# Moving the state-space input operands of a two-block transformer kernel from GpSimd to VectorE

### Which function is being tuned?

```python
def s5_mixer(xn, w_in, lam_re, lam_im, b_re, b_im, c_re, c_im, d_skip, log_dt, w_glu):
    u = (xn @ w_in).astype(f32)
    lam = lax.complex(lam_re, lam_im)
    dt = jnp.exp(log_dt)[:, None]
    a_bar = jnp.exp(lam * dt)                                  # 64 groups x 64 states
    b_bar = ((a_bar - 1.0) / lam)[..., None] * lax.complex(b_re, b_im)   # 64 x 64 x 16
    c_mat = lax.complex(c_re, c_im)
    ...
    def chunk_step(h0, u_t):
        bu = jnp.einsum('tbgh,gph->tbgp', u_t.astype(jnp.complex64), b_bar)
        a_cum, s = lax.associative_scan(binop, (a_elems, bu), axis=0)
        s = s + a_cum * h0[None]
        y = jnp.einsum('tbgp,ghp->tbgh', s, c_mat).real
        return s[-1], y
    ...
```

### What was edited?

The eight sets of input operands are made by VectorE instead of GpSimd, with the same six instructions each (128x448 elements). Each stands in VectorE's program one slot ahead of the slot in which TensorE transposes it. GpSimd keeps the powers, the scaled b_bar and the turn factors, which it now makes at its third step instead of its seventh.

```diff
-            def pool_s5_inputs(i):
-                if i == 0:
-                    pool.wait_ge(blocks, 4 * qk_chunks[0].nu)
-                if i >= 2:
-                    pool.wait_ge(*at_("aux_ready", prep.aux["p", i - 2, 1]))
-                s5_inputs("pool", pool, pool, i, s5_tmp_pool).then_inc(*by("s5_pset", prep.i, i))
-                pool.wait_ge(*at_("s5_pset", prep.i, i))
...
             pool_s5_powers()
-            pool_s5_inputs(0)
             for n in range(NUSED):
                 if n == 3:
-                    pool_s5_inputs(1)
-                    pool_s5_inputs(2)
-                    pool_s5_inputs(3)
-                if n == 7:
-                    for i in range(4, KT):
-                        pool_s5_inputs(i)
                     pool_s5_turns()
...
+            def dve_inputs(s, i):
+
+                if i == 0:
+                    dve.wait_ge(*at_("s5_bbar", 0))
+                if i >= 2:
+                    dve.wait_ge(*at_("aux_ready", s.aux["p", i - 2, 1]))
+                s5_inputs("dve", dve, V, i, s5_tmp_pool).then_inc(*by("s5_pset", s.i, i))
+                dve.wait_ge(*at_("s5_pset", s.i, i))
+
             def dve_prep(s, t):
+                if t + 1 in PREP_P:
+                    dve_inputs(s, PREP_P[t + 1])
                 if t not in PREP_Z:
                     return
                 i = PREP_Z[t]
```

### What did one profiled run look like?

How to read it: one execution, slowest core, us unless ns; L and a number is a source line. 1 busy time by engine, 2 the same in 40 slices (tenths; PEclk the granted TensorE clock), 3 DMA queues, 4 the chain that set the end, 5 groups by cost and what they waited for, 6 DMA issues and landing times.

```text
span 2253.0 us, 33467 instructions
## 1 busy us (share of the span) xinstructions
PE 2204.2 (98%) x12919; PEld 1847.6 (82%) x12919; DVE 1391.8 (62%) x2306; ACT 1106.1 (49%) x1927; POOL 415.3 (18%) x472
## 2 busy tenths in 40 slices
PE   7899999999999999999999999999999999999999
PEld 6787777788877777777877899998888768999987
DVE  6976565746645444454574488885444475888843
ACT  7545655533454545463433355563343583555532
POOL 7752032126202020210000011100024000111000
PEclk9999999999999999999999999999999999999999
DMA  7354212134332223224373377752322303877422
GB/s 222 125 171 133 75 57 93 39 112 149 106 115 73 87 66 102 67 80 167 123 238 110 112 180 184 180 131 84 113 94 94 131 2 103 197 184 182 124 99 77
DMA packets 216540, 269.42 MB, mean 120 GB/s; under 512 B 30571, under 2 KB 142642, under 8 KB 216384
## 3 DMA queue, kind: packets, MB, share of 16 engines
q1 hardware_dynamic: 171308, 219.26, 29.9%
q0 software_dynamic: 21120, 20.97, 6.1%
q10 hardware_dynamic: 23956, 27.04, 3.7%
HBM read 248.34 MB, written 23.10 MB: 120 GB/s over the span
## 4 chain that ended last, share of the span: by engine, by line
PE 84%; DVE 10%; issue 2%; ACT 2%; POOL 1%; DMA 0%; SPq 0%; ACTq 0%; DVEq 0%; POOLq 0%
PE G L2711 23%; PE G L2713 23%; PE G L2712 23%; DVE w_lo L2129 1%; PE X L2720 1%; PE X L2862 1%; PE X L2873 1%; PE X L2850 1%; PE X L2889 1%; PE G L2896 1%; PE G L2910 1%; PE X L2876 1%; PE X L2713 1%; PE X L2711 1%; PE X L2712 1%
## 5 line engine op out<-in xcount | busy, mean ns | idle before, releaser
L2711 PE MATMUL G<-w_hi,u_hi 128*128 128x512 f32 x1536 | 621.4, 405 | 4.0 <-issue 2.1
L2713 PE MATMUL G<-w_hi,u_lo 128*128 128x512 f32 x1536 | 600.0, 391 | 0.0
L2712 PE MATMUL G<-w_lo,u_hi 128*128 128x512 f32 x1536 | 598.6, 390 | 0.0
L2129 DVE SCALAR_TENSOR_TENSOR w_lo<-raw,par,w_hi 128x512 fp32r<-128x512 f32 x320 | 246.9, 807 | 227.2 <-ACT w_hi L1519 226.8
L2711 PEld LDWEIGHTS G<-w_hi,u_hi 128*128 128x128 f32 x1536 | 288.6, 188 | 70.4 <-issue 8.7
L2711 PE MATMUL G<-u_hi,w_hi 128*128 128x256 f32 (+1 forms) x1008 | 345.9, 343 | 0.2 <-DVE w_lo L2129 0.2
L2713 PEld LDWEIGHTS G<-w_hi,u_lo 128*128 128x128 f32 x1536 | 288.3, 188 | 62.3
L2712 PEld LDWEIGHTS G<-w_lo,u_hi 128*128 128x128 f32 x1536 | 288.9, 188 | 58.8 <-issue 1.9
L2713 PE MATMUL G<-u_hi,w_lo 128*128 128x256 f32 (+1 forms) x1008 | 334.0, 331 | 0.0
L2712 PE MATMUL G<-u_lo,w_hi 128*128 128x256 f32 (+1 forms) x1008 | 333.5, 331 | 0.0
L1519 ACT ACTIVATE w_hi<-raw,par 128x512 fp32r<-128x512 f32 x320 | 205.4, 715 | 131.9 <-PE G L2713 129.0
(11 more groups left out here) (355 smaller groups left out, 3420.3 us busy)
## 6 DMA issues: line engine op xcount, KB each, us to landing
raw<-in_ffn_w_up SPq DMA_DIRECT2D x68, 512.0 KB, 4.5
raw<-in_e_w_in SPq DMA_DIRECT2D x56, 512.0 KB, 4.7
raw<-in_o_w_in SPq DMA_DIRECT2D x56, 512.0 KB, 4.4
att<-in_ffn_w_up SPq DMA_DIRECT2D x40, 512.0 KB, 5.0
att<-in_ffn_w_up POOLq DMA_DIRECT2D x40, 512.0 KB, 7.9
raw<-in_ffn_w_down SPq DMA_DIRECT2D x40, 512.0 KB, 4.5
raw<-in_e_w_out SPq DMA_DIRECT2D x16, 512.0 KB, 4.5
raw<-in_o_w_out SPq DMA_DIRECT2D x16, 512.0 KB, 4.5
```

Of the source, the lines that this page charges most:

```text
L2129: V.scalar_tensor_tensor(w_lo[:, wb[n], k], raw[:, n % RAW, k], gain(name, k0 + k), w_hi[:, wb[n], k].bitcast(F32), ALU.mult, ALU.subtract)\
L2711: pe.matmul(out, lh, rh, start=start, stop=False, skip_group_check=onto)
L2712: pe.matmul(out, lh, rl, start=False, stop=False, skip_group_check=onto)
L2713: return pe.matmul(out, ll, rh, start=False, stop=stop, skip_group_check=onto)
```

### How long did it take before?

| | before |
|---|---|
| time, median of 3 runs | 2256.59 us (2251.77 to 2257.02) |
| time of the profiled execution | 2254.71 us |
| span of the profiled execution | 2253.0 us |
| PE busy | 2204.2 us (98%) |
| DVE busy | 1391.8 us (62%) |
| ACT busy | 1106.1 us (49%) |
| POOL busy | 415.3 us (18%) |
| chain that ended last | PE 84%, DVE 10%, issue 2%, ACT 2%, POOL 1% |

### What was predicted before the run?

VectorE was taken as the limit where the change acts, slowed by GpSimd. Of TensorE's 8.5 us idle and perhaps 4 us of clock, about 8 us were expected back: 2256.6 - 8 is 2248.6 us, range 2240 to 2257.

### Did it help?

Change in run time: +0.77%.

The changed kernel takes 2270.98 us (2269.5 to 2274.57), against 2254.5 us for the kernel before on the same chip, each the median of five runs: ratio 1.0077, 95% interval 1.0066 to 1.0088. It is slower by 16.5 us. (2256.59 us, the figure for the kernel before that stands ahead of the prediction, is the median of the first three of these five runs.)

A forecast was written before the change was run, and what follows sets the result against it.

The forecast's parts named there:

- The step that failed: VectorE, 50 to 134 us: some 13 us earlier after four sets, then loses about 6 us, carried by lead and idle time.
- GpSimd's overlap: VectorE's instructions take 1.37 instead of 0.69 us beside GpSimd's; cost about 29 us (50 to 106 us) and 9 us (114 to 134 us).
- the strongest case against it: TensorE waits for each later set in turn, 15 us of the last four almost bare; about 2264 us, chance 0.11 slower.
- the 1.65 us of the two that the forecast read: GpSimd's own instructions of the input operand sets, claimed to take about 1.65 us each.
- The term that was mis-sized: VectorE's 48 moved instructions: about 0.60 us each, 0.64 us with gap, some 31 us of added work.
- the gain: TensorE recovers about 8 us of 12: 8.5 us idle over the four windows and perhaps 4 us from the clock.

### Why was the prediction wrong?

The forecast was 2248.6 us, faster by 8 us; the change made the kernel slower by 16.5 us (2270.98 against 2254.5 us).

**The main cause.** Each set of input operands takes VectorE 5.3 us and was put one slot, 2.7 us of matmuls, ahead of its use, at a point of VectorE's program that it cannot reach early. TensorE's matmuls stood 18.1 us waiting for the sets, and its granted clock, at the 1.2 GHz level for some 3 to 6 us after each of the five long stalls, fell to a mean of 0.86 to 0.91 between 50 and 150 us where it had been 0.93 to 1.00. In all TensorE was idle 10.2 us more than before between 50 and 175 us, and by an estimate from the mean clocks the lower clock cost another 7.3 us. With the same instructions on VectorE about four slots ahead, and no instruction changed, the kernel took 2255.4 us: 15.6 of the 16.5 us came back.

**The step that failed.** The prediction held that VectorE, relieved of GpSimd's overlap, would be some 13 us earlier after the first four sets and would carry this gain through the later ones. VectorE had the time but could not keep it. In front of the slots at the start of each unit of weights stands the low part of the next weights; it waits for ScalarE's high part, and ScalarE, in order as well, for TensorE: for a buffer of weights to come free (1.55 us) or for results to copy out (5.80 and 10.46 us). VectorE spent 19.6 us in waits for high parts, of which 4.90, 2.98 and 6.34 us stood in front of sets; those three sets it began when TensorE was in the slot before their use, or already waiting, and TensorE stood 3.75, 3.18 and 5.64 us for them. The other two long stalls, 2.15 and 2.92 us, came at the next or next but one set behind such a place: VectorE had worked without a break since and was still late, so there its load counted too. So waits showed at the first four sets (3.75, 2.15, 3.18 us) as at the last four (2.92, 5.64 us). The forecast did name waits for set after set as the strongest case against it, at about 2264 us, but gave them to the last four sets alone, left out the clock and gave the case a chance of 0.11. GpSimd, slower at each instruction (1.39 us on average over the six, not the 1.65 us of the two that the forecast read, which its sum did not use), had no low parts of weights in its program to wait behind (it waited 11.8 us, for TensorE to free the buffers of the sets): its first set was begun at 51.4 us and used at 64.7 us.

**The term that was mis-sized.** The 48 instructions were taken at 0.60 us each, with gaps 31 us in all, scaled from VectorE's output operands. Four of the six write the set with single elements 32 bytes apart, and take 0.98 to 1.01 us; all 48 took 41.8 us without their gaps. With the elements side by side, and still one slot ahead, all took 0.62 us and the kernel 2257.5 us: 13.5 us of the loss came back (the rows of the operand then come out in another order than the reference needs). This and the lead are not separate losses to be added, 15.6 and 13.5 us out of 16.5 us: each shortens the same wait, which is the lateness of a set's end.

**What was right.** GpSimd's instructions did double VectorE's: after the change the output operands took 0.69 us throughout where they had taken up to 1.95 us. The Trainium skill's page "SBUF — State Buffer", in "SBUF: two separate sides", says that the two share a pair of ports under an exclusive lock, that a VectorE instruction with two inputs in SBUF takes part in it against a GpSimd instruction that reads SBUF, and that the loser fully blocks; the trace agrees, on 0.69 against 1.37 us and more and on the small instructions shown in the last section. And the gain was there to be had: with four slots of lead and elements side by side, where the moved instructions did take 0.62 us, the kernel took 2244.7 us, 9.65 us faster than before, close to the 8 us that were forecast for the change without these two edits. With the lead alone it was not: VectorE stayed busy 24 of 25 us, and TensorE waited 5.5 us for the queries and keys that VectorE scales behind the sets (3.3 us before).

**What stays open.** How the recovered time splits between idle time and clock was read from the windows (18.6 to 8.0 us idle and 12.3 to 6.3 us of clock, by an estimate, when the sets moved to four slots ahead); no run held the clock fixed. And the two kernels with elements side by side store the operand's rows in another order than the reference needs, so what a kernel with short sets and the right order would take is not shown.

### What carries over to other kernels?

When work moves to another engine, ask where in that engine's program its start becomes possible, and not only whether the engine has room: an in-order engine that waits for its consumer, here through a third engine, starts what stands behind the wait level with that consumer, and work put there needs a lead, in the consumer's time, longer than itself (here sets of 5.3 us took 2271.0, 2259.0 and 2255.4 us with leads of one, two and about four slots of 2.7 us). Price a moved instruction by its own access pattern and not by a sibling of the same shape. And count a stall of TensorE at more than its idle time, since the matmuls behind it may run at the lower clock.

### What did the runs show of the hardware that was not expected?

On VectorE a float32 instruction on 128x448 elements that writes single elements 32 bytes apart took 0.98 to 1.01 us, and 0.62 us when it wrote runs of 16 elements. The Trainium skill's page "SBUF — State Buffer", in "Door 1: The DMA port swizzle", has a note that accesses which leave a 16-byte line each time pay a penalty; the runs agree in direction, and put it at 0.36 to 0.38 us in 448 elements.

TensorE's clock weighed about as much as its waits: with a lead of one slot, writing the sets side by side cut TensorE's idle time by 5.4 us only (18.6 to 13.2 us), and the kernel by 13.5 us, with the mean granted clock from 50 to 125 us at 0.95 to 1.00 instead of 0.86 to 0.91. By the estimate from the mean clocks that is 7.5 us of clock.

In the kernel before, GpSimd's instructions held up even the smallest of VectorE's. Of twelve instructions of 128x8 elements between 54 and 63 us every second took 0.84 to 1.43 us and the others 0.17 us; each of the six long ones ended within 0.07 us of the end of the GpSimd instruction that was under way. In the changed kernel the same twelve, beside GpSimd instructions of 0.24 to 0.60 us, took 0.17 to 0.22 us. They waited until the other engine's instruction ended, and did not only run at a slower rate (kernel before: start us, us, instruction; 58.44 and 1.39 make 59.83, 58.34 and 1.47 make 59.81):

```profile
58.23 0.17 DVE L2108 SCALAR_TENSOR_TENSOR small<-small 128x8 f32<-128x8 f32 x1
58.44 1.39 DVE L2106 SCALAR_TENSOR_TENSOR small<-small 128x8 f32<-128x8 f32 x1
59.86 0.17 DVE L2107 TENSOR_TENSOR small<-small 128x8 f32<-128x8 f32 x1
```

```profile
58.34 1.47 POOL L1224 TENSOR_TENSOR att<-att,big 128x448 f32<-128x448 f32 x1
```
